# A stick-breaking attention kernel: stick lengths less one times differences of values, in place of differences of stick lengths times values

## The chip, the cores and the metric

The kernel runs as one program on the eight cores of a Trainium2 chip. Each core computes 128 of the 1024 rows of the output. The metric is the device time of the slowest core in microseconds (us). Engines are called PE (matmul), DVE (vector), ACT (scalar), POOL (GpSimd) and SP, which issues all of the kernel's DMAs here.

## What is computed

One hybrid layer: a normalised and modulated input goes through one wide projection; a stick-breaking attention branch (8 heads of 64) and a gated DeltaNet branch (4 heads of 128) follow; both are projected, merged by sigmoid gates, projected again and added to the input. The change is in the attention branch alone:

```python
z = jnp.einsum('bhqd,bhkd->bhqk', qb, kb) * scale
log_keep = jnp.where(valid, jax.nn.log_sigmoid(-z), 0.0)
later = lax.cumsum(log_keep, axis=3, reverse=True) - log_keep
w = jnp.where(valid, jnp.exp(jax.nn.log_sigmoid(z) + later), 0.0)
outs.append(jnp.einsum('bhqk,bhkd->bhqd', w, vb))
```

With s[k] the product of sigmoid(-z) over the keys from k to the query, and s[1024] = 1, the weight of key k is s[k+1] - s[k].

## The kernel before, in words

**Stages.** The first 340 us compute the projections of all 1024 rows (keys and values of the attention among them, which are stored to a scratch in DRAM, `kv_dram`, in four chunks of 256 columns) and the DeltaNet recurrence. The last stage, `sp_end`, `pe_end`, `act_end` and `dve_end` (lines 1995 to 2168), holds the attention, the projections of the core's own 128 rows ("own units", numbered 0 to 17), and the output. The order of the work on each engine is the order in which these four functions write it; engines meet by semaphores alone.

**Own units.** Unit o has 1 MB of weights (`own_raw`, 128 partitions of 8 KB). `load_own` (L1631, SP) loads it, into a ring of five places, so that load o waits for unit o-4 on PE; `split_hi_own` (L1639, ACT for o from 5) makes the high part, `split_lo_own` (L1647, DVE for o from 4) the rest, `own_unit` on PE does 24 matmuls from both (helper `three`, L239 to L241), and `keep_own` (L1676 ff., ACT) takes the result out of PSUM; PE's unit o, from 7 on, waits for the `keep_own` of unit o-1. Units 2 to 5 are gate columns, 6 to 13 merge gates, 14 to 17 the branch projections. Loads 18 to 21 are the output weights `wout`.

**Attention, per head h.** `scores` (PE, two heads at a time), `keep` (L1803, ACT: sigmoid(-z) into `stick`, 128 x 1024), `scan` (L1815, DVE: running product from the right, in place), `pieces` (L1822, DVE: neighbour differences of `stick` into `wdif`), `flips` (PE: eight transposes of `wdif`), `copy_w` (L1840, ACT: two copies from PSUM into `wT`), and after each second head `values` (PE, L1857: `wT` times `vrows`). `stick` and `wdif` have two buffers each.

**Orders that matter.** In iteration h of its loop, DVE does `scan(h+1)`, `pieces(h+1)`; then at h = 0 `sum_queries(1)` (L1707) and `scale_squares`, at h = 1 `scale_queries(1)` and `normalize_out`, at h = 2 `low_queries(1)`; then `split_lo_own` of units 5+2h and 6+2h. ACT does in iteration h `split_hi_own(5+2h)`, `keep_own(3+2h)`, `copy_w(h)`, `keep(h+2)`, `keep_own(4+2h)`, then `split_hi_own(6+2h)`; at h = 0 two table loads (L2099, L2102) stand ahead of the latter, and at h = 1 `keep_own(5)` comes first. SP issues load 6, `vrows` chunk 0 (L2010), loads 7 and 8, `vrows` chunk 1 (L2014), `gate` (L2016), loads 9 to 17, `xres`, loads 18 to 21.

Of the kernel before, what the change touches and what calls it, by code (L numbers as in the profile page):

```python
# [15 lines left out]
F32R = mybir.dt.float32r  # L16
ALU = mybir.AluOpType
ACT = mybir.ActivationFunctionType
X = mybir.AxisListType.X

P = 128
# [5 lines left out]
CHUNK = 256  # L27
# [10 lines left out]
def hybrid_block(nc, xT, xown, cols, ada1, adag, adab, rows_in, w1, wdn, wkv, wba, wown, const, real, out):  # L38
    _, KT, S = xT.shape
    D = KT * P  # L40
    ST = S // P
# [4 lines left out]
    SBH = SBW // HD  # L46
# [10 lines left out]
    with ctx:  # L57
# [4 lines left out]
        def place(name, at, shape, dt=F32):  # L62

            at = int(at * KB)
            assert at % 32 == 0 and at + int(np.prod(shape[1:])) * 4 <= size, (name, at)
            return nc.alloc_sbuf_tensor_at(name, shape, dt, offset=base + at)
# [13 lines left out]
        def sem(name):  # L80
            return ctx.enter_context(nc.semaphore(name))
# [3 lines left out]
        def bank(i):  # L85
            return psum[:, i, :]
# [4 lines left out]
        r = Region(64, 72)  # L91
# [10 lines left out]
        silu_c = r("silu_c", [P, KT])  # L102
        eps_ap = r("eps_ap", [P, 1])
        share = r("share", [P, 1])
        state = r("state", [P, DNH, P])
        outer = r("outer", [P, 256])

# [2 lines left out]
        r = Region(96, 104)  # L110
# [36 lines left out]
        r = Region(154, 162)  # L147
# [4 lines left out]
        r = Region(182, 188)  # L152
# [29 lines left out]
        r = Region(20, 28)  # L182
# [12 lines left out]
        own_hi = [place(f"own_hi{i}", at, [P, KT, CHUNK], F32R) for i, at in enumerate(OWN_AT)]  # L195
        own_raw = [place(f"own_raw{i}", at + 8, [P, KT, CHUNK]) for i, at in enumerate(OWN_AT)]
        own_lo = [place(f"own_lo{i}", at + 8, [P, KT, CHUNK], F32R) for i, at in enumerate(OWN_AT)]
        wout = [place(f"wout{n}", at, [P, KT, CHUNK]) for n, at in enumerate((112, 120, 128, 170))]
        r = Region(128, 136.125)
        stick = [r(f"stick{i}", [P, S + 8]) for i in range(2)]  # L200

        qsq = outer
        floor = place("floor", 170, [P, S])
        wdif = [place(f"wdif{i}", 174 + 4 * i, [P, S]) for i in range(2)]
        wdifr = [place(f"wdifr{i}", 174 + 4 * i, [P, S], F32R) for i in range(2)]
        r = Region(72, 104)
        oT = r("oT", [P, 2, KT, P], F32R)
        y = r("y", [P, 2, D])
# [37 lines left out]
        def turn_r(out_, in_):  # L246
            return nc.tensor.transpose(out_.bitcast(F32R), in_, identr[:, :])  # L247
# [1292 lines left out]
        def pool_middle(pool):  # L1540
# [44 lines left out]
        q_step = [sem(f"a_q_step{i}") for i in range(2)]  # L1585

        QS_SUMS, QS_TABLE, QS_NORMED, QS_MM, QS_HI, QS_LO = 1, 2, 3, 4, 5, 6
        (z_mm, keep_ok, one_ok, scan_ok, dif_ok, t_mm, w_ok, v_mm, floor_ok) = (sem("a_" + n) for n in (
            "z_mm", "keep_ok", "one_ok", "scan_ok", "dif_ok", "t_mm", "w_ok", "v_mm", "floor_ok"))
        (silu_ok2, og_ok, o_mm, o_hi, o_lo, dn_ok, sb_mm, y_ok2, yt_mm, yt_ok, f_ok) = (sem("f_" + n) for n in (  # L1590
            "silu", "og", "o_mm", "o_hi", "o_lo", "dn_ok", "sb_mm", "y", "yt_mm", "yt_ok", "ok"))
        OUT_NORMED = 6
# [9 lines left out]
        def load_own(sp, o):  # L1602


            if o == 0:
                sp.wait_ge(u_mm, 3 * ST)
            elif o == 1:
                sp.wait_ge(u_mm, NU - ST + 4)
            elif o == 2:
                sp.wait_ge(u_mm, NU)  # L1610
            elif o == 3:
                sp.wait_ge(own_mm, 1)
            elif o == 4:
                sp.wait_ge(g["Y"], ST)
            elif o == 5:
                sp.wait_ge(g["out"], OUT_SUM)
                sp.wait_ge(spilled[3], 16)
            elif o == 6:
                sp.wait_ge(kt_mm, 2 * PAIRS)
            elif o < F0:  # L1620
                sp.wait_ge(own_mm, o - RING + 1)
            elif o < F0 + 2:
                sp.wait_ge(own_mm, B0)
            elif o == F0 + 2:
                sp.wait_ge(dif_ok, SBH)
            else:
                sp.wait_ge(t_mm, 2 * SBH)
            if o >= F0:

                sp.wait_ge(own_in[slot(o)], 16 * (loads(o) - 1))  # L1630
            sp.dma_start(wout[o - F0][:] if o >= F0 else own_raw[slot(o)][:], wown[o]).then_inc(own_in[slot(o)], 16)  # L1631
# [165 lines left out]
        def keep(act, h):  # L1797

            act.wait_ge(z_mm, h + 1)
            if h >= 2:  # L1800
                act.wait_ge(dif_ok, h - 1)
            z = psum[:, 2 * (h % 2):2 * (h % 2) + 2, :].rearrange("p a b -> p (a b)")
            nc.scalar.activation(stick[h % 2][:, 0:S], z, ACT.Sigmoid, scale=-1.0).then_inc(keep_ok, 1)  # L1803

        def scan_floor(dve):

# [4 lines left out]
        def scan(dve, h):  # L1811

            dve.wait_ge(keep_ok, h + 1)
            s_ = stick[h % 2][:, 0:S][:, ::-1]
            nc.vector.tensor_tensor_scan(s_, s_, floor[:][:, ::-1], 1.0, ALU.mult, ALU.max).then_inc(scan_ok, 1)  # L1815

        def pieces(dve, h):

            dve.wait_ge(scan_ok, h + 1)
            if h >= 2:  # L1820
                dve.wait_ge(t_mm, 2 * (h - 1))
            nc.vector.tensor_tensor(wdif[h % 2][:], stick[h % 2][:, 1:S + 1], stick[h % 2][:, 0:S], ALU.subtract).then_inc(dif_ok, 1)  # L1822

        def flips(pe, h):
            pe.wait_ge(dif_ok, h + 1)
            for half in range(2):
                if h == 0:
                    pe.wait_ge(kt_lo, 2 * PAIRS)
                else:
                    pe.wait_ge(w_ok, 2 * (h - 1) + half + 1)  # L1830
                for kb in range(4):
                    t = turn_r(bank(4 + half)[:, P * kb:P * kb + P], wdifr[h % 2][:, 512 * half + P * kb:512 * half + P * kb + P])
                t.then_inc(t_mm, 1)

        def copy_w(act, h):
            for half in range(2):
                act.wait_ge(t_mm, 2 * h + half + 1)
                if h >= 2:
                    act.wait_ge(v_mm, h // 2)
                nc.scalar.copy(wT[:, h % 2, 4 * half:4 * half + 4].rearrange("p k q -> p (k q)"), bank(4 + half)).then_inc(w_ok, 1)  # L1840

        def v_bank(pair):

# [2 lines left out]
        def values(pe, pair):  # L1846
            c = pair // 2
            pe.wait_ge(w_ok, 4 * pair + 4)
            pe.wait_ge(v_in[c], 16)
            if pair == 0:  # L1850
                pe.wait_ge(own_ok, 6)
            if pair == PAIRS - 1:
                pe.wait_ge(o_lo, 1)
            for kb in range(ST):
                for i in range(2):
                    at = P * (pair % 2) + HD * i
                    t = nc.tensor.matmul(v_bank(pair)[HD * i:HD * i + HD, P * pair:P * pair + P], vrows[:, c, kb, at:at + HD],  # L1857
                                         wT[:, i, kb, :], start=kb == 0, stop=kb == ST - 1, skip_group_check=True)
            t.then_inc(v_mm, 1)
# [132 lines left out]
        def splits_at(h):  # L1992
            return [o for o in (5 + 2 * h, 6 + 2 * h) if o < F0]

        def sp_end(sp):

            load_own(sp, 1)
            for c in range(2):
                sp.wait_ge(spilled[c], 16)
                sp.dma_start(krows[:, c], kv_dram[c]).then_inc(k_in[c], 16)  # L2000
            load_own(sp, 2)
            load_own(sp, 3)
            spill(sp, 3)
            load_own(sp, 4)
            load_own(sp, 5)
            load_own(sp, 6)

            sp.wait_ge(own_mm, 2)
            sp.wait_ge(spilled[2], 16)
            sp.dma_start(vrows[:, 0], kv_dram[2]).then_inc(v_in[0], 16)  # L2010
            for o in range(7, 9):
                load_own(sp, o)
            sp.wait_ge(spilled[3], 16)
            sp.dma_start(vrows[:, 1], kv_dram[3]).then_inc(v_in[1], 16)  # L2014
            sp.wait_ge(gate_out, 16)
            sp.dma_start(gate[:], g_dram.to_broadcast([P, D])).then_inc(gate_in, 16)  # L2016
            for o in range(9, F0):
                load_own(sp, o)

            sp.wait_ge(silu_ok2, 2)  # L2020
            sp.dma_start(xres[:], xown).then_inc(x_own_in, 16)
            for o in range(F0, NO):
                load_own(sp, o)
            for n in range(NM):
                sp.wait_ge(f_ok, n + 1)
                sp.dma_start(out[:, CHUNK * n:CHUNK * n + CHUNK], res[:, CHUNK * n:CHUNK * n + CHUNK]).then_inc(stored, 16)
            sp.wait_ge(stored, 16 * NM)
# [43 lines left out]
        def act_end(act):  # L2071
# [1 line left out]
            for n in range(2 * PAIRS - 2):  # L2073
                high_keys(act, n)
            act.preload_act_table_set("sigmoid_and_others")
            act.wait_ge(one_ok, 2)
            keep(act, 0)
            for n in range(2 * PAIRS - 2, 2 * PAIRS):
                high_keys(act, n)
# [36 lines left out]
        def dve_end(dve):  # L2116
            low_queries(dve, 0)

            for i in range(2):
                nc.vector.memset(stick[i][:, S:S + 1], 1.0).then_inc(one_ok, 1)  # L2120
            for n in range(2 * PAIRS - 2):
                low_keys(dve, n)
            split_hi_own(dve, 4)
# [1 line left out]
            scan(dve, 0)  # L2125
            for n in range(2 * PAIRS - 2, 2 * PAIRS):
                low_keys(dve, n)
            pieces(dve, 0)
            split_lo_own(dve, 4)
            for h in range(SBH):  # L2130
                if h + 1 < SBH:
                    scan(dve, h + 1)
                    pieces(dve, h + 1)
                if h == 1:
                    scale_queries(dve, 1)
                    normalize_out(dve)
# [126 lines left out]
```

## Time and profile before

| | us |
|---|---|
| runs of the kernel before | 492.36, 492.44, 476.28 (median 492.36) |
| the profiled execution | 473.75 |
| span of its slowest core (core 1) | 472.0 |
| PE busy in that span | 415.7 (88%) |
| DVE, ACT, POOL busy | 288.9, 178.9, 93.8 |

The profiled execution lies below the three runs that were timed; the shares are means over stages that differ, so the last stage is read by itself below.

### The profile page before, as it was taken

The numbers are of one execution on the slowest core, as the hardware profiler recorded it, in microseconds if no ns is written. First come the engines' busy times: TensorE is split into PE (matmuls) and PEld (weight loads), VectorE is DVE, ScalarE is ACT, GpSimd is POOL, SyncE is SP. The second block draws the span as 40 slices with busy tenths as digits, with TensorE's granted clock in tenths as the row PEclk, the third lists the DMA queues.
The fourth block names the chain that finished last, engine by engine and source line by source line (L and its number), as shares of the span: only waits on it lengthen the run. The fifth ranks groups of instructions, "written<-read, shape, count | busy, mean of one in ns | idle before, by whom it ended". The sixth has DMA issues, their size and how long they took to land.

```text
span 472.0 us, 7884 instructions; the slowest of 8 cores (467.2 to 472.0 us)
## 1 busy us (share of the span) xinstructions
PE 415.7 (88%) x3318; PEld 369.3 (78%) x3318; DVE 288.9 (61%) x437; ACT 178.9 (38%) x342; POOL 93.8 (20%) x39
## 2 busy tenths in 40 slices
PE   5959899999795995999999999999979787982987
PEld 5936577899684894888879989999978676871986
DVE  1646644166759859379973543343598794979422
ACT  2553323315583360222242222313147663774110
POOL 0112301305275352220310430122151000000000
PEclk9985999999898898899999999999979888997899
DMA  7998620040205031366506425062485993742901
GB/s 213 355 281 258 196 69 2 1 135 0 90 0 180 0 136 43 124 144 187 170 3 203 78 92 180 0 213 56 149 267 165 288 317 133 246 178 85 309 9 44
DMA packets 26694, 66.06 MB, mean 140 GB/s; under 512 B 15650, under 2 KB 17698, under 8 KB 20516
## 3 DMA queue, kind: packets, MB, share of 16 engines
q1 hardware_dynamic: 26660, 65.57, 44.2%
q8 instruction: 26, 0.43, 0.4%
q14 instruction: 8, 0.07, 0.1%
HBM read 57.70 MB, written 7.87 MB: 139 GB/s over the span
## 4 chain that ended last, share of the span: by engine, by line
PE 65%; DVE 16%; ACT 6%; issue 6%; DMA 3%; POOL 2%; SPq 0%; DVEq 0%; ACTq 0%
PE psum L239 14%; PE psum L241 13%; PE psum L240 13%; PE psum L329 5%; PE psum L1977 3%; PE psum L247 3%; DVE cacc L733 3%; DVE stick L1815 2%; DMA adagb<-adag 2%; DVE own_lo L1647 2%; PE psum L1163 2%; PE psum L1792 2%; ACT own_hi L1639 1%; PE psum L340 1%; PE psum L955 1%
## 5 line engine op out<-in xcount | busy, mean ns | idle before, releaser
L239 PE MATMUL psum<-kv_hi,hhi 128*128 128x256 f32 (+1 forms) x256 | 76.6, 299 | 0.0
L240 PE MATMUL psum<-kv_lo,hhi 128*128 128x256 f32 (+1 forms) x256 | 72.3, 282 | 0.0
L241 PE MATMUL psum<-kv_hi,hlo 128*128 128x256 f32 (+1 forms) x256 | 72.2, 282 | 0.0
L239 PEld LDWEIGHTS psum<-kv_hi,hhi 128*128 128x128 f32 x256 | 48.5, 189 | 3.0 <-issue 2.5
L240 PEld LDWEIGHTS psum<-kv_lo,hhi 128*128 128x128 f32 x256 | 48.6, 190 | 0.0
L241 PEld LDWEIGHTS psum<-kv_hi,hlo 128*128 128x128 f32 x256 | 48.5, 189 | 0.0
L239 PE MATMUL psum<-own_hi,hhi 128*128 128x256 f32 x112 | 34.7, 310 | 5.6 <-issue 3.9
L1647 DVE TENSOR_TENSOR own_lo<-own_raw,own_hi 128x2048 fp32r<-128x2048 f32 x14 | 31.8, 2286 | 12.3 <-ACT own_hi L1639 12.3
L733 DVE SCALAR_TENSOR_TENSOR cacc<-dnT,par,cacc 128x1023 f32<-128x1023 f32 (+2 forms) x24 | 37.0, 1542 | 0.9
L239 PE MATMUL psum<-hhi,w3hi 128*128 128x512 f32 (+1 forms) x96 | 37.1, 387 | 0.0
L241 PE MATMUL psum<-hhi,w3lo 128*128 128x512 f32 (+1 forms) x96 | 35.7, 372 | 0.0
L240 PE MATMUL psum<-hlo,w3hi 128*128 128x512 f32 (+1 forms) x96 | 35.7, 372 | 0.0
L241 PE MATMUL psum<-own_hi,hlo 128*128 128x256 f32 x112 | 33.3, 297 | 0.0
L240 PE MATMUL psum<-own_lo,hhi 128*128 128x256 f32 x112 | 33.2, 297 | 0.0
L682 POOL TENSOR_TENSOR w3lo<-w3raw,w3hi 128x1024 fp32r<-128x1024 f32 x8 | 20.9, 2613 | 55.8 <-ACT w3hi L678 55.8
L1647 POOL TENSOR_TENSOR own_lo<-own_raw,own_hi 128x2048 fp32r<-128x2048 f32 x4 | 18.3, 4567 | 60.5 <-ACT own_hi L1639 45.7
L239 PEld LDWEIGHTS psum<-own_hi,hhi 128*128 128x128 f32 x112 | 23.0, 206 | 8.3 <-issue 8.3
L580 POOL TENSOR_TENSOR kv_lo<-kv_raw,kv_hi 128x2048 fp32r<-128x2048 f32 (+1 forms) x4 | 18.6, 4646 | 53.4 <-ACT kv_hi L576 53.4
L1639 ACT CAST own_hi<-own_raw 128x2048 fp32r<-128x2048 f32 x15 | 28.3, 1906 | 0.8 <-DMA own_raw<-wown 0.8
L329 PE MATMUL psum<-ident 128*128 128x128 f32 x172 | 23.3, 307 | 5.0 <-DMA ones<-const 5.0
L329 PEld LDWEIGHTS psum<-ident 128*128 128x128 f32 x172 | 22.9, 162 | 5.0 <-DMA ones<-const 5.0
L239 PE MATMUL psum<-hhi,w1hi 128*128 128x512 f32 x64 | 26.4, 413 | 0.0
(262 smaller groups left out, 932.5 us busy)
## 6 DMA issues: line engine op xcount, KB each, us to landing
own_raw<-wown SPq DMA_DIRECT2D x18, 1024.0 KB, 6.6
ada<-ada SPq DMA_DIRECT2D x8, 1024.0 KB, 8.4
xt<-xT SPq DMA_DIRECT2D x4, 1024.0 KB, 11.4
kv_raw<-wkv SPq DMA_DIRECT2D x4, 1024.0 KB, 5.4
w3raw<-wdn SPq DMA_DIRECT2D x8, 512.0 KB, 4.3
kv_scratch<-rowbuf SPq DMA_DIRECT2D x4, 1024.0 KB, 7.5
adagb<-adag SPq DMA_DIRECT2D x8, 512.0 KB, 5.2
wout<-wown SPq DMA_DIRECT2D x4, 1024.0 KB, 12.1
```

The lines of the kernel that those rows point to most:

```text
L239: nc.tensor.matmul(out_, lh, rh, start=first, stop=False, skip_group_check=True)
L240: nc.tensor.matmul(out_, lh, rl, start=False, stop=False, skip_group_check=True)
L241: return nc.tensor.matmul(out_, ll, rh, start=False, stop=last, skip_group_check=True)
L247: return nc.tensor.transpose(out_.bitcast(F32R), in_, identr[:, :])
L329: nc.tensor.transpose(bank(0)[:, 0:P], ident[:, :], ident[:, :])
L580: nc.gpsimd.tensor_tensor(kv_lo[c][:], kv_raw[c][:], cast(kv_hi[c][:]), ALU.subtract).then_inc(kv_split_lo, 1)
L682: nc.gpsimd.tensor_tensor(w3lo[i % 3][:], w3raw[i % 3][:], cast(w3hi[i % 3][:]), ALU.subtract).then_inc(w3_lo, 1)
L733: f = nc.vector.scalar_tensor_tensor(out=acc[:, j:], in0=raw[:, 0:S - j], scalar=tap(DNH + t, TAPS - 1 - j), in1=acc[:, j:], op0=ALU.mult, ...
L1163: t = nc.tensor.matmul(bank(0)[:, P * h:P * h + P], dnT[:, h, P * r:P * r + P], state[:, h, :], start=True, stop=True)
L1639: copy(own_hi[slot(o)][:], own_raw[slot(o)][:]).then_inc(own_hi_ok[o % 2], 1)
L1647: subtract(own_lo[slot(o)][:], own_raw[slot(o)][:], cast(own_hi[slot(o)][:]), ALU.subtract).then_inc(own_lo_ok[o % 2], 1)
L1977: t = nc.tensor.matmul(f_cols(n), yT[:, kt, :], wout[n][:, kt, :], start=kt == 0, stop=kt == KT - 1, skip_group_check=True)
```

## The change

The sum over keys of (s[k+1] - s[k]) v[k] is the same as the sum of (s[k] - 1)(v[k-1] - v[k]) with v[-1] = 0. The changed kernel forms it so:

- `pieces` is gone (eight times); `flips` turns `stick` itself and waits for the scan.
- `copy_w` subtracts one on the way (an ACT activation with a bias column of -1).
- `value_steps(c)`, twice on DVE, turns chunk c of `vrows` into v[k-1] - v[k]: it needs a second copy of the chunk, `vprev`, moved by one key. Keys lie on 128 partitions (key 128 st + p on partition p), so `load_values` fills `vprev` by two DMAs: partitions 1 to 127 from rows 0 to 126 of the scratch (127 rows of 8 KB), and partition 0 from row 127, shifted by one block.
- `vprev` has one buffer: SP's loads of chunk 1 wait for `value_steps(0)`.
- `wout[2]` and `wout[3]` change places, with other waits for loads 20 and 21; two one-column memsets of `stick` go, and two small memsets come.

```diff
-        stick = [r(f"stick{i}", [P, S + 8]) for i in range(2)]
+        stick = [r(f"stick{i}", [P, S]) for i in range(2)]
+        stickr = [place(f"stickr{i}", 128 + 4 * i, [P, S], F32R) for i in range(2)]
+        vprev = place("vprev", 174, [P, ST, CHUNK])
...
             elif o == F0 + 2:
-                sp.wait_ge(dif_ok, SBH)
+                sp.wait_ge(scan_ok, SBH)
+                sp.wait_ge(dv_ok, 2)
...
             if h >= 2:
-                act.wait_ge(dif_ok, h - 1)
+                act.wait_ge(t_mm, 2 * (h - 1))
...
-        def pieces(dve, h):
-
-            dve.wait_ge(scan_ok, h + 1)
-            if h >= 2:
-                dve.wait_ge(t_mm, 2 * (h - 1))
-            nc.vector.tensor_tensor(wdif[h % 2][:], stick[h % 2][:, 1:S + 1], stick[h % 2][:, 0:S], ALU.subtract).then_inc(dif_ok, 1)
+        def value_steps(dve, c):
+
+            dve.wait_ge(v_in[c], 16 * 3)
+            dve.wait_ge(one_ok, 1)
+            nc.vector.tensor_tensor(vrows[:, c], vprev[:], vrows[:, c], ALU.subtract).then_inc(dv_ok, 1)
 
         def flips(pe, h):
-            pe.wait_ge(dif_ok, h + 1)
+            pe.wait_ge(scan_ok, h + 1)
...
-                nc.scalar.copy(wT[:, h % 2, 4 * half:4 * half + 4].rearrange("p k q -> p (k q)"), bank(4 + half)).then_inc(w_ok, 1)
+                nc.scalar.activation(wT[:, h % 2, 4 * half:4 * half + 4].rearrange("p k q -> p (k q)"), bank(4 + half), ACT.Identity,
+                                     bias=minus_one[:, 0:1]).then_inc(w_ok, 1)
...
-            pe.wait_ge(v_in[c], 16)
+            pe.wait_ge(dv_ok, c + 1)
...
+        def load_values(sp, c):
+            if c:
+                sp.wait_ge(dv_ok, 1)
+            else:
+                sp.wait_ge(red_ok, 4)
+                sp.wait_ge(kn_ok, 4)
+            sp.dma_start(vrows[:, c], kv_dram[2 + c]).then_inc(v_in[c], 16)
+            sp.dma_start(vprev[1:P], kv_dram[2 + c, 0:P - 1]).then_inc(v_in[c], 16)
+            sp.dma_start(vprev[0:1, 1:ST], kv_dram[2 + c, P - 1:P, 0:ST - 1]).then_inc(v_in[c], 16)
...
-            sp.dma_start(vrows[:, 0], kv_dram[2]).then_inc(v_in[0], 16)
+            load_values(sp, 0)
             for o in range(7, 9):
                 load_own(sp, o)
             sp.wait_ge(spilled[3], 16)
-            sp.dma_start(vrows[:, 1], kv_dram[3]).then_inc(v_in[1], 16)
+            load_values(sp, 1)
...
-            pieces(dve, 0)
             split_lo_own(dve, 4)
             for h in range(SBH):
                 if h + 1 < SBH:
                     scan(dve, h + 1)
-                    pieces(dve, h + 1)
+                if h in (0, 3):
+                    value_steps(dve, h // 3)
```

## Rows read from the trace of the kernel before

**Rows 1.** Chain that ended last, 360 to 440 us: start us, us, what
```profile
369.53 1.28 ACT L2099
...
373.10 1.91 ACT own_hi L1639
...
377.24 2.29 DVE stick L1815
379.56 1.23 DVE wdif L1822
...
399.18 1.91 ACT own_hi L1639
...
434.88 1.24 DVE wdif L1822
```

**Rows 2.** Transfers that 366 to 376 us touch: kind, KB, us to landing
```profile
own_raw<-wown SPq DMA_DIRECT2D x1, 1024.0 KB, 17.1
```

**Rows 3.** SP's queue, DMA issues in order of time: start us, us
```profile
358.68 0.38 SPq L2010 DMA_DIRECT2D vrows<-kv_scratch  x1
...
363.00 0.64 SPq L2014 DMA_DIRECT2D vrows<-kv_scratch  x1
363.69 0.78 SPq L2016 DMA_DIRECT2D gate<-g_scratch  x1
...
368.85 0.33 SPq L1631 DMA_DIRECT2D own_raw<-wown  x1
```

**Rows 4.** Line of each group on DVE and ACT: xcount | busy us, mean ns
```profile
L1647 DVE TENSOR_TENSOR own_lo<-own_raw,own_hi 128x2048 fp32r<-128x2048 f32 x14 | 31.8, 2286 | 12.3 <-ACT own_hi L1639 12.3
L1822 DVE TENSOR_TENSOR wdif<-stick 128x1024 f32<-128x1024 f32 x8 | 9.8, 1225 | 0.2
...
L1840 ACT COPY wT<-psum 128x512 f32<-128x512 f32 x16 | 8.7, 600 | 1.7 <-PE psum L247 1.7
...
L1687 ACT ACTIVATE merges<-psum 128x256 f32<-128x256 f32 x8 | 3.1, 392 | 10.0 <-PE psum L241 10.0
...
L1683 ACT COPY zraw<-psum 128x256 f32<-128x256 f32 x4 | 1.5, 376 | 4.0 <-PE psum L241 4.0
```

**Rows 5.** DVE in order of time: start us, us, line, output, inputs
```profile
368.82 0.42 DVE L1707 TENSOR_TENSOR outer<-qrow 128x256 f32<-128x256 f32 x1
...
369.68 2.28 DVE L1647 TENSOR_TENSOR own_lo<-own_raw,own_hi 128x2048 fp32r<-128x2048 f32 x1
375.03 2.29 DVE L1647 TENSOR_TENSOR own_lo<-own_raw,own_hi 128x2048 fp32r<-128x2048 f32 x1 [3.07 <-ACT own_hi L1639]
...
405.64 1.23 DVE L1822 TENSOR_TENSOR wdif<-stick 128x1024 f32<-128x1024 f32 x1
406.78 4.49 DVE L1647 TENSOR_TENSOR own_lo<-own_raw,own_hi 128x2048 fp32r<-128x2048 f32 x2
```

**Rows 6.** The tile vrows: DMA to landing us min/median/max, its two loads
```profile
DMA to landing us min/median/max: 10.3/13.4/16.5
```

**Rows 7.** Stretches: length, PE, PEld, DVE, ACT, POOL busy, PEclk, DMA share, GB/s
```profile
312.00:316.00 4.00, 4.00 (x37) 4.00 (x37) 1.82 (x5) 0.88 (x2) 0.00 (x0) 1.00 0.87 369
...
370.00:375.00 5.00, 2.94 (x16) 2.97 (x17) 1.96 (x1) 4.89 (x7) 0.00 (x0) 0.77 1.02 301
...
435.00:440.00 5.00, 3.84 (x21) 3.84 (x22) 4.37 (x4) 2.48 (x4) 0.00 (x0) 0.50 1.01 308
```

**Rows 8.** PE in order of time: first matmul of units 5, 9 and 11
```profile
372.06 0.35 PE L239 MATMUL psum<-own_hi,hhi 128*128 128x256 f32 x1 [3.24 <-issue]
...
399.43 0.36 PE L239 MATMUL psum<-own_hi,hhi 128*128 128x256 f32 x1 [0.56 <-ACT merges L1687]
...
409.17 0.36 PE L239 MATMUL psum<-own_hi,hhi 128*128 128x256 f32 x1 [0.67 <-issue]
```

**Rows 9.** ACT in order of time, units 5 and 9, head 2 and 4
```profile
376.70 0.37 ACT L1683 COPY zraw<-psum 128x256 f32<-128x256 f32 x1 [1.70 <-PE psum L241]
...
385.98 1.90 ACT L1639 CAST own_hi<-own_raw 128x2048 fp32r<-128x2048 f32 x1 [0.77 <-DMA own_raw<-wown]
...
390.13 1.07 ACT L1840 COPY wT<-psum 128x512 f32<-128x512 f32 x2
395.15 1.02 ACT L1803 ACTIVATE stick<-psum 128x1024 f32<-128x1024 f32 x1 [3.95 <-PE psum L1792]
```

More of the change, by code:

```diff
@@ L104, in hybrid_block @@
         share = r("share", [P, 1])
+        minus_one = r("minus_one", [P, 1])
         state = r("state", [P, DNH, P])
@@ L197, in hybrid_block @@
         own_lo = [place(f"own_lo{i}", at + 8, [P, KT, CHUNK], F32R) for i, at in enumerate(OWN_AT)]
-        wout = [place(f"wout{n}", at, [P, KT, CHUNK]) for n, at in enumerate((112, 120, 128, 170))]
+        wout = [place(f"wout{n}", at, [P, KT, CHUNK]) for n, at in enumerate((112, 120, 170, 128))]
         r = Region(128, 136.125)
-        stick = [r(f"stick{i}", [P, S + 8]) for i in range(2)]
+        stick = [r(f"stick{i}", [P, S]) for i in range(2)]
+        stickr = [place(f"stickr{i}", 128 + 4 * i, [P, S], F32R) for i in range(2)]
         qsq = outer
         floor = place("floor", 170, [P, S])
-        wdif = [place(f"wdif{i}", 174 + 4 * i, [P, S]) for i in range(2)]
-        wdifr = [place(f"wdifr{i}", 174 + 4 * i, [P, S], F32R) for i in range(2)]
+        vprev = place("vprev", 174, [P, ST, CHUNK])
         r = Region(72, 104)
@@ L1587, in hybrid_block @@
         QS_SUMS, QS_TABLE, QS_NORMED, QS_MM, QS_HI, QS_LO = 1, 2, 3, 4, 5, 6
-        (z_mm, keep_ok, one_ok, scan_ok, dif_ok, t_mm, w_ok, v_mm, floor_ok) = (sem("a_" + n) for n in (
-            "z_mm", "keep_ok", "one_ok", "scan_ok", "dif_ok", "t_mm", "w_ok", "v_mm", "floor_ok"))
+        (z_mm, keep_ok, one_ok, scan_ok, dv_ok, t_mm, w_ok, v_mm, floor_ok) = (sem("a_" + n) for n in (
+            "z_mm", "keep_ok", "one_ok", "scan_ok", "dv_ok", "t_mm", "w_ok", "v_mm", "floor_ok"))
         (silu_ok2, og_ok, o_mm, o_hi, o_lo, dn_ok, sb_mm, y_ok2, yt_mm, yt_ok, f_ok) = (sem("f_" + n) for n in (
@@ L1800, in keep @@
             if h >= 2:
-                act.wait_ge(dif_ok, h - 1)
+                act.wait_ge(t_mm, 2 * (h - 1))
             z = psum[:, 2 * (h % 2):2 * (h % 2) + 2, :].rearrange("p a b -> p (a b)")
-            nc.scalar.activation(stick[h % 2][:, 0:S], z, ACT.Sigmoid, scale=-1.0).then_inc(keep_ok, 1)
+            nc.scalar.activation(stick[h % 2][:], z, ACT.Sigmoid, scale=-1.0).then_inc(keep_ok, 1)
         def scan_floor(dve):
@@ L1813, in scan @@
             dve.wait_ge(keep_ok, h + 1)
-            s_ = stick[h % 2][:, 0:S][:, ::-1]
+            s_ = stick[h % 2][:, ::-1]
             nc.vector.tensor_tensor_scan(s_, s_, floor[:][:, ::-1], 1.0, ALU.mult, ALU.max).then_inc(scan_ok, 1)
-        def pieces(dve, h):
-            dve.wait_ge(scan_ok, h + 1)
-            if h >= 2:
-                dve.wait_ge(t_mm, 2 * (h - 1))
-            nc.vector.tensor_tensor(wdif[h % 2][:], stick[h % 2][:, 1:S + 1], stick[h % 2][:, 0:S], ALU.subtract).then_inc(dif_ok, 1)
+        def value_steps(dve, c):
+            dve.wait_ge(v_in[c], 16 * 3)
+            dve.wait_ge(one_ok, 1)
+            nc.vector.tensor_tensor(vrows[:, c], vprev[:], vrows[:, c], ALU.subtract).then_inc(dv_ok, 1)
         def flips(pe, h):
-            pe.wait_ge(dif_ok, h + 1)
+            pe.wait_ge(scan_ok, h + 1)
             for half in range(2):
@@ L1831, in flips @@
                 for kb in range(4):
-                    t = turn_r(bank(4 + half)[:, P * kb:P * kb + P], wdifr[h % 2][:, 512 * half + P * kb:512 * half + P * kb + P])
+                    t = turn_r(bank(4 + half)[:, P * kb:P * kb + P], stickr[h % 2][:, 512 * half + P * kb:512 * half + P * kb + P])
                 t.then_inc(t_mm, 1)
@@ L2075, in act_end @@
             act.preload_act_table_set("sigmoid_and_others")
-            act.wait_ge(one_ok, 2)
+            act.wait_ge(one_ok, 1)
             keep(act, 0)
@@ L2117, in dve_end @@
             low_queries(dve, 0)
-            for i in range(2):
-                nc.vector.memset(stick[i][:, S:S + 1], 1.0).then_inc(one_ok, 1)
+            nc.vector.memset(minus_one[:], -1.0)
+            dve.wait_ge(red_ok, 4)
+            nc.vector.memset(vprev[0:1, 0, :], 0.0).then_inc(one_ok, 1)
             for n in range(2 * PAIRS - 2):
```

## The prediction

> **What bounds the kernel now.** The page's busy shares give PE 88%, but that is a mean; the change lies in the last stage, so I read the chain of waits there first. Between 360 and 440 us the chain isn't PE's: it passes through ACT's table load and split, DVE's scans and `pieces`, a split that follows a keep, and again `pieces` [rows 1]. Four of the eight `pieces` end on it in sight: those at 379.56 and 434.88 stand there by name, and two more (heads 3 and 6) are covered by a piece the trace calls "issue". Each is 1.225 us [rows 4]. Second, the queue of SP: `vrows` chunk 0 is issued at 358.68, chunk 1 at 363.00, `gate` at 363.69, the weights of unit 9 at 368.85 [rows 3]. Third, how they land: `vrows` after 10.3 and 16.5 us [rows 6], unit 9's weights after 17.1 [rows 2]. That is a queue served in order: 368.85 + 17.1 = 385.95, and ACT, which waited for a DMA, starts on them at 385.98 [rows 9]. From 370 to 375 the 16 DMA engines are all busy (share 1.02) and move 301 GB/s, 18.4 GB/s each; from 312 to 316, nearly alone, a busy one moves 369 / (16 x 0.87) = 26.5 GB/s [rows 7]. So DMA is the resource without slack just where the change puts more transfers.
>
> **What goes.** Eight `pieces`, 9.8 us of DVE. On the chain about four of them count, 4 x 1.2 us. `flips` waits for the scan in their place. `keep(h+2)` now waits for `flips(h)`, but in ACT's order it stands behind `copy_w(h)`, which waits for the same: nothing. A copy with a bias in place of one without: bounds from the nearest pair, an ACTIVATE of 128 x 256 from PSUM at 392 ns beside a COPY at 376 [rows 4]; 16 times 0.02 to 0.04 us, at most 0.6 in all (600 ns each now [rows 4]); a gain is excluded, as no work goes. I take 0, as ACT waits for PE after most of them. The new memsets replace memsets. The loads of `wout` are let go about 1 us earlier or as before: nothing.
>
> **What comes on DVE.** `value_steps` is a subtraction of 128 x 2048 floats, the size of `split_lo_own`: 2.286 us [rows 4], twice. The second stands at h = 3 between `scan(4)` and the splits of units 11 and 12, where `pieces(4)` stood (405.64, then 406.78 [rows 5]): +2.3 - 1.2 = 1.1 us, and PE's unit 11 starts right behind that split (409.17 [rows 8]), so it counts.
>
> **What comes on the queue.** Two more loads of 1 MB and two of 7 KB. The 1 MB one names 127 partitions of 8 KB, 1,040,384 bytes. Every big load of before names 128 rows (or 32 or 64), which sixteen engines share evenly, 8 rows each; 127 has no divisor but itself. The trace has no such load, so I bound it from both sides: spread over 16 engines as the others are, 1.04 MB at 301 GB/s is 3.5 us; on one engine it is 39.3 us at 26.5 GB/s and 56.5 us at 18.4. Below nothing is excluded, since the bytes are added. These ends are far apart; nearest by bytes is the load of `vrows` itself, nearest by the way it can be divided is none. I take one engine, as an even deal of 127 rows over more than one isn't possible.
>
> The Trainium skill (DMA: Bandwidth & Descriptors, "Why a DMA increments its semaphore by 16 and not by 1") says that a DMA from SP runs on the largest number of engines up to 16 that divides the slowest dimension of both sides, and gives 127 partitions as a case that runs on one. No row here shows it; by it the one-engine price holds, and the even one is out.
>
> *First wait.* The moved load is issued right behind chunk 0, which lands at 358.68 + 10.3 = 369.0. On its one engine it follows that: for the first 8 us the loads of units 7 and 8 keep all engines loaded (18.4 GB/s, 147 KB), the other 893 KB go at 26.5 GB/s, 33.7 us. Landing 410.7. DVE is in `value_steps(0)`'s wait all that time, and behind it on DVE stand `sum_queries(1)` (ACT's second table load waits for its result), the splits of units 5 and 6 (PE's unit 5 waits for the first), and all later scans. Steps end at 413.0; `sum_queries` was at 368.82 [rows 5]: 44 us late.
>
> *Second wait.* SP holds chunk 1 until those steps are done, and behind chunk 1 in its queue stand `gate` and the weights of unit 9 and all later ones. From 413.0: the one engine first owes its shares of units 7 and 8 (131 KB, 4.9 us, to 415.6), then of chunk 1 (2.5, to 418.1), then the moved load: some 15 us beside 4.5 MB of other loads (18.4 GB/s, 276 KB), the other 764 KB at 26.5, 28.8 us, together 43.8: 461.9. Then `gate` and unit 9, 3.7 us: unit 9's weights are there at about 466, where DVE and ACT without that would have come by about 427 (385.98 + 44, less the DVE work of h = 1 that got shorter and the waits filled by then). ACT stops in `split_hi_own(9)`; behind it stand `keep_own(7)`, `copy_w(2)`, `keep(4)`. PE gets as far as `scores(2)`; unit 8 needs `keep_own(7)`.
>
> *From there.* The split ends at 467.9, `keep_own(7)` at 468.3. PE's unit 8 then takes 4.6 us, as unit 5 did after its rest (372.06 to 376.70 [rows 8, 9]; PE's granted clock after its long rest shows 0.50, or 1.2 GHz, at 435 to 440 [rows 7]): 473.0, in which `copy_w(2)` and `keep(4)` fit (1.07 and 1.02 [rows 9]). `keep_own(8)` to 473.4, where the split of unit 10 starts. It was at 399.18 [rows 1]: +74.2. Add 1.1 for `value_steps(1)`, whose data came at 462; take off 2.4 for the two `pieces` still ahead on the chain: +72.9. The other savings lie inside the waits.
>
> **Sum.** 473.75 + 72.9 = 546.7, say 547 us, against the profiled execution's own time. The median of the three runs shown is 18.6 us above that execution; were the changed kernel timed like those, it would be near 566, so the range goes above this.
>
> **Rivals.**
> A. *The 127 rows are spread evenly.* For it: every 1 MB load so far is. Chunk 0 at 369.0, the moved load at 372.5, steps to 374.8: `sum_queries` 6.0 us late. The table load at 369.53 is then over already, the split of unit 6 (375.03 [rows 5]) is some 5 late; `pieces(2)` and `pieces(3)` gone give back 2.4, so `scores(2)` is 2.8 late; +1.1, -2.4: +1.5, so 475. It decides if engines share without an even deal. This is the case that is not slower. If the moved loads also came in time, about four `pieces` less 1.1 would remain: 470, which is still no change that can be told.
> B. *One engine, but the weights behind it don't queue.* Unit 9 would come early, and the second wait would be `value_steps(1)` alone: data 461.9, steps to 464.2, against 406.78: +57.4, less 2.4: 529. For it: other engines are free; against it: `vrows`, `gate` and unit 9 landed in the order of issue.
> C. *One engine at the loaded rate throughout*, as all eight cores read: 56.5 in place of 41.7 and 43.8, +27.5: 574. Against it: 15 of 16 engines of each core rest, so less is read than from 312 to 316.
> D. *The change in the arithmetic doesn't reach the chain* (only DVE saves): that is A's 470.
>
> **How the numbers follow.** Forecast 0.75 (own range 532 to 566), B 0.06, C 0.08, A with D 0.11. The range 520 to 585 holds the first three and leaves A out. A measurement of this kernel tells about 2%, 9.5 us, from no change. Faster by more needs more than all that A can save: 0.01. Same 0.10, slower 0.89.
>
> **What would show it.** Landing times: the moved load near 40 us in each chunk, beside some 10 for chunk 0; the DMA share near a sixteenth (0.06) from about 380 to 410 with some 26 GB/s; DVE idle before the first steps until about 411, released by a DMA; ACT idle before the split of unit 9 until about 466; PE idle in both stretches and its clock at 0.50 after them; steps at 2.29 us. Wrong it would be if that load landed within 10 us (A, about 475), or if the second stretch of waiting stood before `value_steps(1)` and not before unit 9 (B).

## The result, and the profile after

The changed kernel is slower: the ratio of its time to that of the kernel before is 1.161, with a 95% interval of 1.146 to 1.177. Its six runs lie between 547.02 and 565.57 us (median 555.2; the kernel before, six runs, 474.85 to 492.44, median 482.39). The ratio isn't that of the medians, as it compares fast runs alone (552.1 us in the mean against 475.4); in the others some cores ran slower at a lower granted clock. The profiled execution took 547.02 us, the least of the six, with a span of 545.2 on its slowest core, core 7.

The chain that ended last (start us, us, what) shows where the time came from; these are its pieces for DMAs and for SP's queue from 359.9 us on, with the first steps between them:

```profile
359.94 0.33 SPq L2003
360.31 0.38 SPq L2004
360.74 48.52 DMA vprev<-kv_scratch
409.28 2.30 DVE vrows L1823
411.65 0.33 SPq L2003
412.02 0.38 SPq L2004
412.44 21.17 SPq L2005
433.66 1.44 SPq L2028
435.14 32.18 DMA own_raw<-wown
```

From 360 to 467 us the chain is one `vprev` load, one subtraction, the second `vprev` load seen through SP, and the weights that stood behind it. In the kernel before the same stretch of work took until 386 [rows 9] and ran through DVE, ACT and PE [rows 1]. The waits of 355 to 480 us (who waited for whom: us, times, longest):

```profile
DVE vrows L1823 <- DMA vprev<-kv_scratch: 41.6, 1, 41.6
...
ACT own_hi L1641 <- DMA own_raw<-wown: 40.7, 1, 40.7
```

Two waits for DMA of some 41 us each; the other long rows are engines behind them. DVE and ACT in order of time, at the ends of the two waits (start us, us, line, output, inputs, idle before):

```profile
409.28 2.29 DVE L1823 TENSOR_TENSOR vrows<-vprev,vrows 128x2048 f32<-128x2048 f32 x1 [41.60 <-DMA vprev<-kv_scratch]
411.49 0.42 DVE L1709 TENSOR_TENSOR outer<-qrow 128x256 f32<-128x256 f32 x1
```
```profile
467.34 1.90 ACT L1641 CAST own_hi<-own_raw 128x2048 fp32r<-128x2048 f32 x1 [40.68 <-DMA own_raw<-wown]
...
474.52 3.71 ACT L1641 CAST own_hi<-own_raw 128x2048 fp32r<-128x2048 f32 x2
```

`sum_queries` (`outer`) starts at 411.49, where it started at 368.82 [rows 5]; the split of unit 10 starts at 474.52, where it started at 399.18 [rows 1], 75.3 us later. That is already the loss; behind it the kernel runs as before, some 2 us shorter.

The same can be read on every core: from SP's issue of `vrows` chunk 0 (L2010 before, L2003 after) to the end of the core's span. Before, that is 111.3 to 113.3 us on the eight cores, 112.5 in the mean; after, it is 183.7 to 186.9, 185.1 in the mean. The change costs 72.6 us there.

The stretches (length; PE, PEld, DVE, ACT, POOL busy; PEclk; DMA share; GB/s) show what the DMA engines did meanwhile:

```profile
370.00:380.00 10.00, 0.00 (x0) 0.00 (x0) 0.00 (x0) 1.08 (x1) 0.00 (x0) 0.69 0.06 27
380.00:390.00 10.00, 0.00 (x0) 0.00 (x0) 0.00 (x0) 0.00 (x0) 0.00 (x0) 0.50 0.53 177
...
400.00:410.00 10.00, 0.00 (x0) 0.00 (x0) 0.72 (x1) 0.00 (x0) 0.00 (x0) 0.50 0.06 26
420.00:430.00 10.00, 8.16 (x84) 7.70 (x84) 9.59 (x18) 6.42 (x8) 0.00 (x0) 1.00 0.06 26
...
460.00:470.00 10.00, 0.33 (x1) 0.36 (x2) 0.73 (x1) 2.66 (x4) 0.00 (x0) 0.50 0.06 27
```

A share of 0.06 is one engine in sixteen, and it moves 26 to 27 GB/s. In the first wait the others work beside it only from 384 to 392, when the weights of units 7 and 8 have been issued. In the kernel before the share was 1.02 in a stretch like these, at 301 GB/s [rows 7]. PE rests through the first three and its granted clock falls to 0.50, the 1.2 GHz level. SP's queue (start us, us) shows one more thing:

```profile
360.31 0.38 SPq L2004 DMA_DIRECT2D vprev<-kv_scratch  x1
360.74 6.54 SPq L2005 DMA_DIRECT2D vprev<-kv_scratch  x1
367.32 16.63 SPq L1633 DMA_DIRECT2D own_raw<-wown  x1
```

L2004 is the load of 127 rows, L2005 the one of 7 KB behind it, L1633 the weights of unit 7. Issues that took 0.3 to 0.8 us before [rows 3] take 6.5 and 16.6 us: SP itself is held behind the long load.

### The profile page after: what moved, and what is told of

Its sections match the earlier page's. It is cut to its first block, busy times and chain, and to the rows that moved or that the text cites. A ratio compares the mean times of both kernels' runs of the same rounds, so it can differ in the third digit from the quotient of the medians.

```text
span 545.2 us, 7880 instructions; the slowest of 8 cores (539.7 to 545.2 us)
## 1 busy us (share of the span) xinstructions
PE 412.7 (76%) x3318; PEld 367.1 (67%) x3318; DVE 284.0 (52%) x431; ACT 179.9 (33%) x342; POOL 93.5 (17%) x39
## 4 chain that ended last, share of the span: by engine, by line
PE 56%; DMA 17%; DVE 11%; issue 5%; SPq 5%; ACT 4%; POOL 2%; ACTq 0%; DVEq 0%
PE psum L240 12%; PE psum L242 11%; PE psum L241 11%; DMA vprev<-kv_scratch 9%; DMA own_raw<-wown 6%; PE psum L330 4%; SPq L2005 4%; PE psum L1979 3%; PE psum L248 3%; DVE cacc L734 2%; PE psum L1164 1%; DVE own_lo L1649 1%; PE psum L956 1%; PE psum L341 1%; PE psum L1186 1%
## 5 line engine op out<-in xcount | busy, mean ns | idle before, releaser
L1641 ACT CAST own_hi<-own_raw 128x2048 fp32r<-128x2048 f32 x15 | 28.3, 1906 | 40.7 <-DMA own_raw<-wown 40.7
L241 PE MATMUL psum<-own_lo,hhi 128*128 128x256 f32 x112 | 33.6, 300 | 0.0
L683 POOL TENSOR_TENSOR w3lo<-w3raw,w3hi 128x1024 fp32r<-128x1024 f32 x8 | 21.2, 2655 | 54.2 <-ACT w3hi L679 54.2
L1823 DVE TENSOR_TENSOR vrows<-vprev,vrows 128x2048 f32<-128x2048 f32 x2 | 4.6, 2280 | 41.6 <-DMA vprev<-kv_scratch 41.6
L330 PE MATMUL psum<-ident 128*128 128x128 f32 x172 | 22.1, 297 | 5.3 <-DMA ones<-const 5.3
```

Source lines behind the costliest of these rows:

```text
L241: nc.tensor.matmul(out_, lh, rl, start=False, stop=False, skip_group_check=True)
L330: nc.tensor.transpose(bank(0)[:, 0:P], ident[:, :], ident[:, :])
L683: nc.gpsimd.tensor_tensor(w3lo[i % 3][:], w3raw[i % 3][:], cast(w3hi[i % 3][:]), ALU.subtract).then_inc(w3_lo, 1)
L1641: copy(own_hi[slot(o)][:], own_raw[slot(o)][:]).then_inc(own_hi_ok[o % 2], 1)
```

## The experiments

The time of a kernel is that of its slowest core, and this holds also what one core loses ahead of the last stage. In the profiled executions of e1, e2, e3, e5 and e6 one core issues chunk 0 some 7 to 10 us after all the others; in those of the kernels before and after none does. So the last stage is given by itself here, from the issue of chunk 0 to the end of the span, on the eight cores of each profiled execution:

| | least, mean and most of eight cores, us |
|---|---|
| before | 111.3, 112.5, 113.3 |
| changed | 183.7, 185.1, 186.9 |
| e1, 128 rows | 108.9, 111.0, 113.0 |
| e2, 112 and 15 rows | 110.1, 112.5, 114.8 |
| e3, 125 and 2 rows | 120.9, 125.1, 129.3 |
| e4, chunk 1 behind unit 11 | 183.9, 186.7, 188.4 |
| e5, no moved load | 106.1, 108.0, 109.4 |
| e6, spread and placed | 104.6, 105.2, 105.8 |
| e8, chunk 1 behind unit 9 | 181.8, 183.2, 184.5 |
| e9, chunk 1 alone spread | 147.0, 148.5, 150.3 |
| e10, chunk 0 alone spread | 149.4, 150.4, 152.4 |

These are one execution each, on several chips. An edit that changes the count of loads also sets the wait of `value_steps` to it; that line isn't printed below.

**A load of 128 rows (e1) and one of 112 with one of 15 (e2).** Is it the count of 127, or the second megabyte and its chain?

```diff
...
             else:
+                sp.wait_ge(one_ok, 1)
...
-            sp.dma_start(vprev[1:P], kv_dram[2 + c, 0:P - 1]).then_inc(v_in[c], 16)
-            sp.dma_start(vprev[0:1, 1:ST], kv_dram[2 + c, P - 1:P, 0:ST - 1]).then_inc(v_in[c], 16)
+            sp.dma_start(vprev[:], kv_dram[2 + c]).then_inc(v_in[c], 16)
```

> Leaves the shift by one key out: vprev is filled by one load of all 128 rows, unshifted, so the output is another; bytes, order, waits and DVE work stay as in the changed kernel. Theory (127 rows can't be dealt evenly, one DMA engine carries them all): with 128 rows all 16 engines share, the moved load lands within 5 us of chunk 0, DVE's wait before the first steps falls from 41.6 us to under 7, the wait of ACT before unit 9's split from 40.7 to under 6, and the time is near 475 us (470 to 482). Rival (the second megabyte, the three-DMA chain and the hold on SP's queue cost it, whatever the row count): above 530 us.

```diff
-            sp.dma_start(vprev[1:P], kv_dram[2 + c, 0:P - 1]).then_inc(v_in[c], 16)
+            sp.dma_start(vprev[1:113], kv_dram[2 + c, 0:112]).then_inc(v_in[c], 16)
+            sp.dma_start(vprev[113:128], kv_dram[2 + c, 112:127]).then_inc(v_in[c], 16)
```

> The whole computation, with the 127 rows as one load of 112 and one of 15 rows. Theory: 112 rows go over 16 engines (7 rows each) and 15 over 15 (one each), so it lands like a load of 128 rows and the time is near 476 us (471 to 483). Rival 1 (any load whose rows don't start at a multiple of 8 partitions, or that is not 128 rows, is slow): above 520 us. Rival 2 (the load is slow because it reads the scratch shifted by a row): as long as the changed kernel, 547 us.

Measured: e1 481.5 us (median), ratio to the kernel before 1.009 (0.999 to 1.019); e2 482.8, ratio 1.013 (1.005 to 1.021). DVE before the first steps, and ACT before unit 9's split, in e2:

```profile
381.05 2.29 DVE L1823 TENSOR_TENSOR vrows<-vprev,vrows 128x2048 f32<-128x2048 f32 x1 [4.71 <-DMA vprev<-kv_scratch]
```
```profile
400.64 1.92 ACT L1641 CAST own_hi<-own_raw 128x2048 fp32r<-128x2048 f32 x1 [1.42 <-DMA own_raw<-wown]
```

In e1 the two waits are 5.4 and 1.95 us. Nearly the same bytes, order, waits and steps, with 128 rows in place of 127, take 74 us less in the last stage; e2, which computes the whole, takes 73 less with the 127 rows in two loads, still read a row off. All three rivals fall. The times lie at the upper ends of the ranges (482 and 483), but most of what they have above 475 isn't the change's. These are lines of SP's queue on e2's slowest core, the last store to `kv_dram` and the load of chunk 0:

```profile
349.19 0.43 SPq L628 DMA_DIRECT2D kv_scratch<-rowbuf  x1
...
368.59 0.33 SPq L2003 DMA_DIRECT2D vrows<-kv_scratch  x1
```

The other seven cores issue that store between 336.4 and 341.7, and the kernel before at 338.50 on its slowest core. So this core was some 10 us late ahead of all that the change touches; its last stage takes 112.3 us, as before. The median of the eight spans says the same of every run: 470.1 to 471.8 us in e2's four, 469.9 to 472.0 in the seven of the kernel before on that chip. Spread evenly, the change is neither slower nor faster by more than a us or two.

**125 rows and 2 (e3).** Does the price follow the count of engines that can share evenly?

```diff
-            sp.dma_start(vprev[1:P], kv_dram[2 + c, 0:P - 1]).then_inc(v_in[c], 16)
+            sp.dma_start(vprev[1:126], kv_dram[2 + c, 0:125]).then_inc(v_in[c], 16)
+            sp.dma_start(vprev[126:128], kv_dram[2 + c, 125:127]).then_inc(v_in[c], 16)
```

> The whole computation, with the 127 rows as one load of 125 rows and one of 2. Theory (rows are dealt evenly over the largest count of engines, up to 16, that divides them): 125 rows go over 5 engines, 25 rows each, which take 25 x 8 KB / 26.5 GB/s = 7.7 us; DVE's wait before the first steps is 8 to 15 us, between the 4.7 to 5.4 us of the even splits and the 41.6 us of 127 rows, and the DMA share while only that load runs is near 5/16 = 0.31; time 478 to 490 us. Rival (any count that isn't a multiple of 16 falls to one engine): a wait of 40 us and 540 us or more.

DVE's wait, then the stretch of 388 to 392 us, in which only the engines of the 125 rows still worked, on these rows to 389.6 and then on what stood behind them:

```profile
389.62 2.29 DVE L1823 TENSOR_TENSOR vrows<-vprev,vrows 128x2048 f32<-128x2048 f32 x1 [12.07 <-DMA vprev<-kv_scratch]
```
```profile
388.00:392.00 4.00, 0.00 (x0) 0.00 (x0) 2.38 (x2) 0.00 (x0) 0.00 (x0) 0.50 0.31 123
```

A wait of 12.1 us, between 4.7 and 41.6, and a DMA share of 0.31, which is 5 in 16, at 123 GB/s, or 24.6 each: five engines. The rival falls. The time of the one run, 497.9 us, missed its 478 to 490: the profiled core issued chunk 0 at 369.85, while the others issue it between 356.8 and 360.8, so it came to this stage some 10 us late, and ACT waited another 8.7 us for unit 9's weights, which the expectation hadn't counted. On all cores the last stage takes 12.6 us more than before in the mean. SP wasn't held: the issues behind the 125 rows took 0.3 to 0.6 us.

**One load spread, the other not (e9, e10).** Do the two waits stand for themselves?

```diff
-            sp.dma_start(vprev[1:P], kv_dram[2 + c, 0:P - 1]).then_inc(v_in[c], 16)
+            for a, b in ((0, 112), (112, P - 1)) if c == 1 else ((0, P - 1),):
+                sp.dma_start(vprev[a + 1:b + 1], kv_dram[2 + c, a:b]).then_inc(v_in[c], 16)
```

(e10 has `c == 0` in this place.)

> The whole computation; chunk 0 keeps its load of 127 rows, chunk 1 is loaded as 112 and 15. Theory (each 127-row load has a wait of its own: the first that of the first steps, the second that of the weights behind chunk 1): DVE's wait before the first steps stays at 41 to 46 us, ACT's before unit 9's split falls from 40.7 us to under 5, and the time is near 511 us (505 to 518), 36 us off the changed kernel. Rival (the waits aren't separate: work caught up in one is lost in the other, or the first load alone holds all): 530 us or more.

> The whole computation; chunk 0 is loaded as 112 and 15 rows, chunk 1 keeps its load of 127. Theory: DVE's wait before the first steps is 4 to 7 us as with all loads spread; SP issues chunk 1 right after those steps, near 376, unit 9's weights land some 55 us later (as in the changed kernel, 412.0 to 467.3), near 431, and from there the end is 78 us away, as it was there: near 511 us (504 to 518). Rival (the second wait needs the first, since only then is chunk 1 late): under 490 us.

Measured, in one run each: e9 512.25 us, e10 512.97. The two waits of e9:

```profile
411.16 2.29 DVE L1823 TENSOR_TENSOR vrows<-vprev,vrows 128x2048 f32<-128x2048 f32 x1 [43.24 <-DMA vprev<-kv_scratch]
```
```profile
430.72 1.91 ACT L1641 CAST own_hi<-own_raw 128x2048 fp32r<-128x2048 f32 x1 [1.45 <-DMA own_raw<-wown]
```

and of e10:

```profile
373.55 2.29 DVE L1823 TENSOR_TENSOR vrows<-vprev,vrows 128x2048 f32<-128x2048 f32 x1 [7.08 <-DMA vprev<-kv_scratch]
```
```profile
431.50 1.90 ACT L1641 CAST own_hi<-own_raw 128x2048 fp32r<-128x2048 f32 x1 [40.83 <-DMA own_raw<-wown]
```

Each kernel has one of the waits and not the other, and each lies some 38 us above the kernel before on the same chip (474.69, one run) and 34 to 35 below the changed one. In the last stage they take 36.0 and 37.9 us more than before, together 73.9 where the changed kernel takes 72.6 more. The waits are separate and near one size.

**Chunk 1 later in SP's order (e4, e8).** Is the second wait what stands behind the load in the queue?

```diff
-            sp.wait_ge(spilled[3], 16)
-            load_values(sp, 1)
...
-            for o in range(9, F0):
+            for o in range(9, 12):
+                load_own(sp, o)
+            sp.wait_ge(spilled[3], 16)
+            load_values(sp, 1)
+            for o in range(12, F0):
                 load_own(sp, o)
```

> The 127-row loads stay; SP issues the loads of chunk 1 behind the weights of units 9, 10 and 11 and no longer ahead of them. Theory (the second wait is the weights of unit 9 standing behind the 127-row load in SP's queue): the first wait stays at 41 us, ACT no longer waits 40 us for unit 9's weights, and the second wait moves to the second value_steps, at h = 3, with some 10 to 25 us: total 515 to 532 us. Rival (each 127-row load costs its 40 us wherever it stands): 543 to 550 us.

Measured: 549.9 us in the profiled run, the least of three; no gain. The waits moved: DVE's 79.6 us for `vprev` are now two, 46.0 and 33.6, and beside the second ACT waits 34.6 us for the weights of unit 12, which are now the next behind the load. The expectation had overlooked that load 11 waits for unit 6 on PE (a load o waits for unit o-5, not for o-4): it is issued at 426.89, and chunk 1 behind it at 427.3, where the changed kernel issues it at 411.7. So e8 put only unit 9's weights, which wait for nothing late, ahead of chunk 1:

```diff
+            load_own(sp, 9)
             sp.wait_ge(spilled[3], 16)
             load_values(sp, 1)
...
-            for o in range(9, F0):
+            for o in range(10, F0):
```

> The 127-row loads stay, and SP issues the weights of unit 9 ahead of chunk 1 (and still behind units 7 and 8); the loads of chunk 1 start when they did, right after the first steps. Theory (the second wait is what stands behind the 127-row load in SP's queue): ACT no longer waits 40 us for unit 9's weights but some 25 to 32 us for those of unit 10, which land at about 459 where they were used at 474.5: 526 to 536 us. Rival (the second 40 us are lost whatever stands behind the load): 543 to 550 us.

```profile
414.69 0.33 SPq L2003 DMA_DIRECT2D vrows<-kv_scratch  x1
415.06 0.30 SPq L2004 DMA_DIRECT2D vprev<-kv_scratch  x1
415.41 21.31 SPq L2005 DMA_DIRECT2D vprev<-kv_scratch  x1
436.76 1.75 SPq L2029 DMA_DIRECT2D gate<-g_scratch  x1
438.55 14.21 SPq L1633 DMA_DIRECT2D own_raw<-wown  x4
```
```profile
472.36 1.90 ACT L1641 CAST own_hi<-own_raw 128x2048 fp32r<-128x2048 f32 x1 [32.47 <-DMA own_raw<-wown]
```

The first view is SP's queue, the second ACT before unit 10's split. Unit 9 isn't waited for any more and unit 10 is, by 32.5 us, as the theory said; but the time of the one run is 546.45 us and not 526 to 536, in the rival's range. The weights behind the load were used at 472.36, 57.3 us after its issue at 415.06, where 44 had been reckoned; in the changed kernel it is 55.3 (412.02 to 467.34). The 44 is what the prediction gave the load alone; its sum has 53 from the steps to the weights behind it, with the shares of other loads on that engine. So the second wait belongs to whatever is next behind the load (unit 9, 10 or 12), and moving one unit past it gains little: the last stage takes 183.2 us in the mean and not 185.1. What took back the rest of that unit's work wasn't tried.

**The arithmetic alone (e5).** What is the change worth without the moved loads?

```diff
-            nc.vector.tensor_tensor(vrows[:, c], vprev[:], vrows[:, c], ALU.subtract).then_inc(dv_ok, 1)
+            nc.vector.tensor_tensor(vrows[:, c], vrows[:, c], vrows[:, c], ALU.subtract).then_inc(dv_ok, 1)
...
-            sp.dma_start(vprev[1:P], kv_dram[2 + c, 0:P - 1]).then_inc(v_in[c], 16)
-            sp.dma_start(vprev[0:1, 1:ST], kv_dram[2 + c, P - 1:P, 0:ST - 1]).then_inc(v_in[c], 16)
```

> Leaves the moved copy out: no load into vprev, and value_steps subtracts the chunk from itself, so the attention's output is another; all else is the changed kernel. It prices the arithmetic alone: eight subtractions of 128 x 1024 less, two of 128 x 2048 more. Theory: the first steps wait for chunk 0 (2 to 3 us), four of the eight pieces come off the chain: 469 to 474 us, a ratio of 0.99 to 1.00 to the kernel before. Rival (the added DVE steps and the bias in copy_w cost as much as the pieces, on the chain): 476 to 480 us.

Measured: ratio 0.995, 0.977 to 1.013, which holds the times of both. The last stage tells them apart: 108.0 us in the mean of the cores against 112.5, and the median of the eight spans is 465.3 to 467.6 us in the four runs, against 469.9 to 472.0. That is 4.5 us less, near the 4.9 of the theory's four pieces, and the rival falls.

**Spread and placed (e6).** The two loads spread, out of the way of the weights, and the steps where DVE waited for ACT anyway:

```diff
+            sp.wait_ge(spilled[2], 16)
+            load_values(sp, 0)
             load_own(sp, 6)
...
-            sp.wait_ge(spilled[3], 16)
-            load_values(sp, 1)
...
-            for o in range(9, F0):
+            for o in range(9, 12):
+                load_own(sp, o)
+            sp.wait_ge(spilled[3], 16)
+            sp.dma_start(vrows[:, 1], kv_dram[3]).then_inc(v_in[1], 16)
+            load_values(sp, 1)
+            for o in range(12, F0):
                 load_own(sp, o)
...
-                if h in (0, 3):
-                    value_steps(dve, h // 3)
...
                     split_lo_own(dve, o)
+                    if o in (5, 13):
+                        value_steps(dve, o // 13)
```

(`load_values` here loads `vprev` alone, as 112 and 15 rows and the 7 KB; `vrows` chunk 0 keeps its place.)

> The whole computation, the 127 rows as 112 and 15, vprev of chunk 0 loaded ahead of the weights of unit 6 (when the queue was idle), chunk 1 loaded behind the weights of unit 11, and the two value_steps moved behind the splits of units 5 and 13, where DVE waited for ACT. Theory (with its loads spread and its steps in DVE's idle time, the change is worth the pieces on the chain, some 4 x 1.2 us): ratio to the kernel before 0.985 to 0.995, 467 to 471 us beside 474. Rival (the pieces were hidden, or copy_w with a bias, 0.1 us longer 16 times, takes it back): ratio 0.997 to 1.005.

Measured: ratio 0.984, 0.975 to 0.993; it is shorter than both kernels, than the one before by less than 2%. DVE's steps, in order of time, stand without a wait before them:

```profile
380.36 2.29 DVE L1823 TENSOR_TENSOR vrows<-vprev,vrows 128x2048 f32<-128x2048 f32 x1
...
421.32 2.28 DVE L1823 TENSOR_TENSOR vrows<-vprev,vrows 128x2048 f32<-128x2048 f32 x1
```

The last stage takes 105.2 us in the mean, 7.3 less than before and than e2, which has the same spread loads and steps at their first places: the placing of both is worth 1.5%. The 7.3 us are more than the four pieces of the theory (4.9). The chain of the kernel before has a fifth, that of head 0:

```profile
362.10 1.14 DVE wdif L1822
```

Where the rest comes from is open: the kernel before wasn't run with its loads in e6's order.

## Why the prediction was right, and which of its steps missed

*The load of 127 rows on one engine.* Shown, by the share of 0.06 while it ran alone, by e1 and e2 (with 128 rows, or 112 and 15, the price is gone), and by e3 (125 rows on five engines). By the Trainium skill (DMA: Bandwidth & Descriptors, "Why a DMA increments its semaphore by 16 and not by 1") the count of engines is the largest up to 16 that divides the slowest dimension of both sides, here the rows, and the trace agrees: a share of 0.06 for 127 rows, 0.31 for 125. Rival A, an even spread, is out.

*The first wait.* Foreseen: the moved load lands 52.0 us after the issue of chunk 0 (358.68 to 410.7), DVE's later work is 44 us late. Measured: DVE goes on 49.3 us after that issue (359.94 to 409.28), on the eight cores 49 to 51.5, and the later work is 42.7 late (368.82 to 411.49, on different cores). The size is near, but a term in it was wrong: "for the first 8 us the loads of units 7 and 8 keep all engines loaded". They didn't run then; SP was held, unit 7's weights took 16.6 us to issue, and the load had the memory to itself at 26 to 27 GB/s, the unloaded rate that the prediction used for the rest. An estimate by its own rates: 147 KB take 5.5 us at 26.5 GB/s and not 8, so the wait is 2.5 us shorter. Rival C, the loaded rate throughout, is out by this.

*The second wait.* Foreseen: 53 us from the end of the first steps to unit 9's weights (413.0 to 466); measured 55.8 (411.57 to 467.34), and the wait of ACT is 40.7. ACT came to it at 426.7, where 427 was foreseen. Here too the way was partly another: SP was held a second time, and the weights were unissued until 435.14. They were used 32.2 us later, with the share at 0.06 again from 460 on, so they still stood behind the load on its one engine. Whether the hold is any of the 2.8 us above the forecast wasn't tried. Rival B, that what is behind doesn't queue, is out by this wait, and by e8 and e4, where the weights of unit 10 and unit 12 were late in the place of unit 9's.

*From there.* The split of unit 10 was to be 74.2 us late and is 75.3, and the end was to be 72.9 later and is 73.3 (473.75 to 547.02). That it holds to half a us is luck: its two waits were off by near 3 us, one to either side, and the six runs of the changed kernel reach from 547 to 566 us. But the size is no accident of one core: in the last stage the eight cores take 72.6 us more in the mean.

*The small terms.* `value_steps` at 2.28 us is as said. The copy with a bias was mis-sized: 698 ns in place of 600 [rows 4], so 0.1 us each and not 0.02 to 0.04, 1.6 us in all. The nearest pair, taken at half the width, didn't show it; whether it reaches the end wasn't tried.

*Rival A's price.* It was given as +1.5 us for an even spread. e2 is that case, and its last stage takes as long as before (112.5 us, both), e1's 1.5 us less: no change, as the rival had it, and its sign isn't shown.

*The pieces.* The prediction counted four on the chain; the one of head 0 is a fifth. Rival D, that the saving doesn't reach the chain, is out by e5, whose last stage is 4.5 us shorter. Its price was wrong as well: "A's 470" has the pieces taken off, and without them there is no saving from 473.75.

*What would have made it wrong* was named as a landing within 10 us or a second wait before `value_steps(1)`; neither came in the changed kernel (e4 shows the latter, 33.6 us, once the order is altered).

## What to carry to other kernels

Look at the count of rows in a DMA before its bytes: a shift by one row makes 128 into 127, and a load that sixteen engines share becomes one engine's; cut it so that each part divides (112 and 15 here). Each such load cost 36 to 38 us here (e9, e10), the first through the steps that read it, the second through the weights that stood behind it in the queue while its own reader came later. And a saving of a few us of vector work is decided by where the new steps and loads stand: with the same two subtractions the last stage was as long as before in e2, and 7.3 us shorter in e6. To see a few us, compare the stage that was changed on all cores, as the slowest core may have lost more than that ahead of it.

## What the runs showed of the hardware that wasn't expected

The load of 127 rows on one engine held SP itself: the issues behind it took 6.5 and 16.6 us the first time and 21.2 the second (0.3 to 0.8 before), so that the other fifteen engines stood idle (a share of 0.06 from 370 to 380) with the 2 MB of units 7 and 8 waiting to be issued. Behind 125 rows on five engines, 25 each, no issue took more than 0.6 us. How many rows one engine's queue takes before it holds the issuer wasn't measured.
